# Own-token statistics in a chain apart from the halo's, and a separate order table for each engine

## The chip, the cores and the metric

The kernel runs on all 8 cores of one Trainium2 chip. Each core takes 256 of the 2048 tokens and works alone; there is no traffic between cores. The time is that of the slowest core, in microseconds (us) of device time. The engines of a core are TensorE (PE in the profile, PEld its weight loads), VectorE (DVE), ScalarE (ACT), GpSimd (POOL) and SyncE (SP), which here only issues DMAs. Each engine runs its own instructions in the order in which they are written, and waits on semaphores.

## The reference

One residual layer of an encoder, in float32: RMSNorm, one input projection, sliding-window attention (window of two chunks of 64 tokens, 16 query heads on 2 key/value heads, sinks, ALiBi, RMS-normed q and k), cross-attention of 4 heads into 256 memory tokens, a SiLU gate, and one output projection.

```python
u = rms_norm(x, norm_g) @ w_in            # [q 1024 | k 128 | v 128 | memory q 256 | gate 1280]
q, k = rms_norm(q per head), rms_norm(k per head)
logits = q k^T / 8 - slope * |i - j + 64|         # own chunk and the one before
m = max(max(logits), sink)
p = exp(logits - m) / (sum(exp(logits - m)) + exp(sink - m))
y_mix = p v                                # 16 heads
mk, mv = split(rms_norm(mem) @ mem_w_kv);  mk = rms_norm(mk per head)
y_mem = softmax(rms_norm(memory q) mk^T / 8) mv
out = x + ([y_mix | y_mem] * silu(u_gate)) @ w_out
```

Two norms lie in a row: the token's own (1/r over 1024 features) and the per-head one over 64 columns of the product.

## The kernel before, in words

A core has 256 own tokens (two tiles of 128) and a halo of 64 tokens, the chunk before its first, of which it needs only k and v. All matmuls take float32 operands split in two rounded parts (a "hi" part and the rest, "lo"), with three passes (hi hi, lo hi, hi lo). ScalarE writes the hi part of a weight unit (`unit_hi`, L507), VectorE the lo part (`unit_lo`, L678; unit 13's by GpSimd, L483). There are 36 weight units of 128x1024 in the stages KV (k, v, memory q), Q0, Q1 (queries of the two groups), MEM (memory's k, v), G0, G1, G2 (gates) and OUT; they run in the order `ORDER`: KV and Q0 interleaved, then Q1, G0, MEM, G1, G2, OUT. SyncE loads unit j once unit j - 5 has its lo part (L402), in one queue with the token rows `x_tok` (L420, L422), the halo's rows (L424) and the memory.

The unscaled tokens go into the product, so the token's norm is applied afterwards. Its chain: ScalarE squares and sums the raw token rows (`token_stats`, L540; columns 0 and 1 for own tokens, 2 for the halo, 3 and 4 for the memory), VectorE adds epsilon (`token_variances`, L711 and L713), GpSimd takes the power -1/2 (L455, all three columns in one instruction). For the heads: ScalarE squares the product (L608), VectorE sums (L816) and adds the token's variance times epsilon (L831, for the halo L835 and L837), GpSimd takes the power (L468, for the halo L471), VectorE writes the scaled rows `u_norm` (L856) and counts `evac_done`. Then TensorE transposes them (L975, in `take_turn`), and ScalarE and VectorE bring the transposes to `kT`, `mq` and `qT` (L629, L632, L640, L885). The values take the token's norm alone, hi on ScalarE (L545), lo on VectorE (L717).

**What sets the order.** The main loop is counted in half-steps q, 0 to 143: one 512-column step for one token tile. In Q1 a half-step is three matmuls of 512 columns (L1087), in G0 six of 256 (L1120). Tables of the form `{half-step: item}` say at which q TensorE does its extra work: `KEYS_AT` (transposes of the normed keys and memory queries of tile 0 and 1), `HALO_AT`, `Q_AT`, `R_AT`, `QK_AT` (attention scores of a unit, L959, L969), `T_AT` (transposes of its probabilities), `PV_AT` (times values, L986, L996). Q1 is q 32 to 47, G0 48 to 63, MEM 64 to 79, G1 80 to 95, G2 96 to 103, OUT from 104. Before the change VectorE, ScalarE and GpSimd run the same count q, behind a written prologue, and find their work at fixed distances from TensorE's tables (`q - 2 in QK_AT`) or in tables of their own in the same count. Until half-step 58 all transposes pass through one PSUM bank, `LONE_BANK`: each waits until the last one's reader has freed it.

Of the kernel before, what the change touches and what calls it, by code (L numbers as in the profile page):

```python
# [1227 lines left out]
```

## Time and profile before

| what | value |
|---|---|
| median of 3 runs | 152.85 us (152.83 to 163.61) |
| profiled execution, its own time | 152.44 us |
| its span on the slowest core, core 2 | 150.6 us |
| spans of the 8 cores | 148.8 to 150.6 us |
| busy on core 2: PE, DVE, ACT, POOL | 138.3, 117.5, 101.6, 39.7 us |
| moved by DMA | 25.06 MB, mean 166 GB/s |

A busy share is an average over stages; what counts is where TensorE, the busiest engine, stands still or runs at a lower clock, and who ends its wait. In the timelines "[3.63 <-DVE u_norm L856]" behind a row means that the engine stood idle for 3.63 us before it and that this instruction of VectorE released it. The clock column is TensorE's granted clock as a share of full speed: 1.00 is 2.4 GHz, 0.50 is 1.2 GHz.

### The profile page before, as it was taken

The numbers are of one execution on the slowest core, as the hardware profiler recorded it, in microseconds if no ns is written. First come the engines' busy times: TensorE is split into PE (matmuls) and PEld (weight loads), VectorE is DVE, ScalarE is ACT, GpSimd is POOL, SyncE is SP. The second block draws the span as 40 slices with busy tenths as digits, with TensorE's granted clock in tenths as the row PEclk, the third lists the DMA queues.
The fourth block names the chain that finished last, engine by engine and source line by source line (L and its number), as shares of the span: only waits on it lengthen the run. The fifth ranks groups of instructions, "written<-read, shape, count | busy, mean of one in ns | idle before, by whom it ended". The sixth has DMA issues, their size and how long they took to land.

```text
span 150.6 us, 2337 instructions; the slowest of 8 cores (148.8 to 150.6 us)
## 1 busy us (share of the span) xinstructions
PE 138.3 (92%) x783; PEld 117.9 (78%) x783; DVE 117.5 (78%) x263; ACT 101.6 (67%) x216; POOL 39.7 (26%) x38
## 2 busy tenths in 40 slices
PE   6779799997399989999999999998999999999992
PEld 6656577885378789999877789998899888888881
DVE  0358697956998776978997897899999999895343
ACT  3376466889472696999997968848957958772100
POOL 1000000006849040152212204194214268200000
PEclk9999999999758999999999999999999999999999
DMA  5899999999999854030444344052344215300025
GB/s 103 210 308 289 309 325 333 292 247 364 363 314 252 237 177 139 10 129 0 147 136 139 111 170 141 4 188 90 139 141 134 91 55 157 126 0 0 0 93 186
DMA packets 8586, 25.06 MB, mean 166 GB/s; under 512 B 1216, under 2 KB 1984, under 8 KB 8576
## 3 DMA queue, kind: packets, MB, share of 16 engines
q1 hardware_dynamic: 8576, 24.93, 52.9%
q8 instruction: 6, 0.10, 0.3%
q14 instruction: 4, 0.03, 0.2%
HBM read 23.87 MB, written 1.05 MB: 165 GB/s over the span
## 4 chain that ended last, share of the span: by engine, by line
PE 64%; DMA 13%; DVE 11%; SPq 5%; issue 3%; POOL 2%; ACT 1%; DVEq 0%; POOLq 0%; ACTq 0%
PE acc L1120 16%; PE acc L1102 15%; PE acc L1087 8%; PE turn L1087 7%; DMA u_norm<-in_halo 7%; DMA raw<-in_w 6%; PE turn L975 5%; PE sc L959 5%; DVE w_split L678 3%; PE acc L1146 3%; PE turn L986 2%; SPq L413 2%; PE sc L969 1%; PE turn L996 1%; DVE u_norm L856 1%
## 5 line engine op out<-in xcount | busy, mean ns | idle before, releaser
L678 DVE TENSOR_TENSOR w_split<-raw,w_split 128x1024 fp32r<-128x1024 f32 x34 | 42.6, 1257 | 5.4 <-ACT w_split L507 4.9
L507 ACT ACTIVATE w_split<-raw 128x1024 fp32r<-128x1024 f32 x35 | 36.5, 1053 | 7.9 <-DMA raw<-in_w 7.8
L1120 PE MATMUL acc<-xn,w_split 128*128 128x256 f32 x240 | 33.2, 288 | 0.0
L1120 PEld LDWEIGHTS acc<-xn,w_split 128*128 128x128 f32 x240 | 30.4, 191 | 1.1
L1075 PE MATMUL acc<-w_split,xn 128*128 128x512 f32 x96 | 24.8, 400 | 3.1 <-ACT w_split L513 1.9
L478 POOL TENSOR_TENSOR p_score<-p_score,rinv 128x512 f32<-128x512 f32 x12 | 14.4, 1203 | 39.8 <-DVE rinv L786 39.8
L1102 PE MATMUL acc<-w_split,y_split 128*128 128x512 f32 x96 | 23.6, 395 | 0.0
L1075 PEld LDWEIGHTS acc<-w_split,xn 128*128 128x128 f32 x96 | 17.1, 188 | 8.3 <-ACT w_split L513 2.4
L1102 PEld LDWEIGHTS acc<-w_split,y_split 128*128 128x128 f32 x96 | 17.5, 188 | 3.4
L578 ACT ACTIVATE p_score<-p_score,nmax 128x129 f32<-128x129 f32 (+1 forms) x40 | 16.4, 414 | 3.9 <-DVE nmax L757 3.9
L1087 PE MATMUL turn<-w_split,xn 128*128 128x512 f32 x48 | 14.4, 459 | 0.0
L468 POOL TENSOR_TENSOR ur<-uvar,half 128x8 f32<-128x8 f32 (+1 forms) x8 | 12.6, 1585 | 6.5 <-DVE uvar L831 6.0
L1087 PE MATMUL acc<-w_split,y_split 128*128 128x512 f32 x48 | 13.5, 409 | 0.0
L1087 PEld LDWEIGHTS turn<-w_split,xn 128*128 128x128 f32 x48 | 10.7, 229 | 2.4
L757 DVE CUSTOM_DVE_ANT_0 p_score<-sc,alibi_sb,nsnk 128x128 f32<-128x128 f32 x32 | 9.4, 347 | 3.1 <-PE sc L959 2.9
L559 ACT ACTIVATE pT<-turn 128x512 fp32r<-128x512 f32 x12 | 7.1, 594 | 4.1 <-PE turn L975 3.9
L1087 PEld LDWEIGHTS acc<-w_split,y_split 128*128 128x128 f32 x48 | 8.4, 188 | 1.8
L455 POOL TENSOR_TENSOR xr<-xvar,half 128x3 f32<-128x3 f32 x1 | 0.9, 853 | 33.8 <-DVE xvar L711 33.8
L774 DVE TENSOR_TENSOR y<-turn,y_lows 64x256 f32<-64x256 f32 x20 | 8.3, 414 | 1.8 <-ACT y_lows L555 1.6
L959 PE MATMUL sc<-kT,qT 64*128 64x128 f32 x64 | 9.2, 285 | 0.0
L555 ACT ACTIVATE y_lows<-turn 64x512 f32<-64x512 f32 x10 | 5.9, 594 | 4.9 <-PE turn L986 2.4
L959 PEld LDWEIGHTS sc<-kT,qT 64*128 64x128 f32 x64 | 7.7, 187 | 1.8 <-issue 1.3
(102 smaller groups left out, 193.1 us busy)
## 6 DMA issues: line engine op xcount, KB each, us to landing
raw<-in_w SPq DMA_DIRECT2D x35, 512.0 KB, 5.3
x_tok<-in_x SPq DMA_DIRECT2D x2, 512.0 KB, 10.5
y<-in_memT SPq DMA_DIRECT2D x4, 256.0 KB, 9.8
gate<-in_mem SPq DMA_DIRECT2D x2, 512.0 KB, 8.5
gate<-in_xT SPq DMA_DIRECT2D x3, 320.0 KB, 9.2
out<-x_tok SPq DMA_DIRECT2D x3, 256.0 KB, 2.1
raw<-in_w SPq DMA_DIRECT2D x2, 256.0 KB, 5.1
u_norm<-in_halo SPq DMA_DIRECT2D x1, 256.0 KB, 10.1
```

The costliest lines, as they stand in the source:

```text
L468: pool.tensor_tensor(ur[:, st[1], 0:n], uvar[:, st[1], 0:n], half[:, 0:n], ALU.pow).then_inc(u_r, 1)
L478: pool.tensor_tensor(p, p, rinv[:, r, 0:segs].unsqueeze(2).to_broadcast([P, segs, 512 // segs]), ALU.mult).then_inc(p_norm, 1)
L507: act.activation(ws[:, j % W_RING, 0, :], raw[:, j % RAW_RING, :], ACT.Copy).then_inc(w_hi, 1)
L578: last = act.activation(part, part, ACT.Exp, bias=nmax[:, r, s:s + 1], scale=-1.0, accum_out=den[:, r, s:s + 1])
L678: dve.tensor_tensor(ws[:, j % W_RING, 1, :], raw[:, j % RAW_RING, :], ws[:, j % W_RING, 0, :].bitcast(F32), ALU.subtract).then_inc(w_lo, 1)
L757: last = dve.tensor_tensor_reduce(score_parts(u)[:, s, 0:width], sc[:, cols], add, -1.0, first, ALU.add, ALU.min, nmax[:, r, s:s + 1])
L774: last = dve.tensor_tensor(dst, hi, lo, ALU.add)
L959: last = pe.matmul(sc[:, s * P:(s + 1) * P], qT[rows, c, 2 * s:2 * s + 2, :].rearrange("p a b -> p (a b)"), keys, start=True, stop=True)
L1075: last = pe.matmul(stage_bank[acc_bank(n, tile)][:], x_part(k, a, slice(tile * P, (tile + 1) * P)), weights(n, b, slice(0, 512)), start=(k ...
L1087: last = pe.matmul(bank[:], tok, weights(n, b, slice(0, 512)), start=(k == 0 and (a, b) == PASSES[0]), stop=(k == KT - 1 and (a, b) == PAS ...
L1102: last = pe.matmul(bank[:], ys[:, k, a, t * P:(t + 1) * P], weights(n, b, slice(0, 512)), start=(k == 0 and (a, b) == PASSES[0]), stop=Fal ...
L1120: last = pe.matmul(bank[:, j * TOK:(j + 1) * TOK], weights(n, b, slice(first_col + j * P, first_col + (j + 1) * P)), x_part(k, a, slice(0, ...
```

## The change

The line of own tokens is split from the halo's: `xvar`, `xeps` and `xr` are computed for columns 0 and 1 as soon as these two sums are there, and for column 2 in separate instructions later. The halo's values (hi part) get their own place. All engines get tables of their own: VectorE counts 88 slots, ScalarE 67, GpSimd 19, each with its items in its own order, and the prologues become table entries. TensorE keeps its 144 half-steps with new places for the extra work. SyncE's order is the same. The tables are long; here are those that the argument speaks of (what the names hold is told above).

```diff
-QK_AT = {53: 0, 57: 1, 62: 2, 68: 3, 72: 4, 78: 5, 81: 6, 90: 7, 97: 8, 102: 9, 105: 10, 111: 11}
-T_AT = {62: 0, 64: 1, 71: 2, 76: 3, 82: 4, 88: 5, 91: 6, 100: 7, 107: 8, 111: 9, 115: 10, 121: 11}
-PV_AT = {69: 0, 73: 1, 78: 2, 86: 3, 89: 4, 95: 5, 98: 6, 105: 7, 119: 9, 128: 11}
-KEYS_AT = {36: 0, 42: 1}
-HALO_AT = 48
-Q_AT = {47: (0, 0), 49: (0, 1), 65: (1, 0), 66: (1, 1)}
+QK_AT = {56: 0, 61: 1, 65: 2, 68: 3, 74: 4, 78: 5, 89: 6, 95: 7, 103: 8, 107: 9, 112: 10, 115: 11}
+T_AT = {66: 0, 67: 1, 74: 2, 81: 3, 85: 4, 95: 5, 97: 6, 107: 7, 114: 8, 116: 9, 119: 10, 123: 11}
+PV_AT = {73: 0, 79: 1, 83: 2, 90: 3, 96: 4, 102: 5, 103: 6, 112: 7, 120: 9, 128: 11}
+KEYS_AT = {41: 0, 45: 1}
+Q_AT = {50: (0, 0), 53: (0, 1), 69: (1, 0), 70: (1, 1)}
+HALO_AT, R_AT = 49, 60
...
+EXP_AT = {29: 0, 31: 1, 34: 2, 39: 3, 40: 4, 45: 5, 48: 6, 50: 7, 56: 8, 58: 9, 59: 10, 62: 11}
+X_STATS_AT = {11: 0, 13: 1, 15: 2}
+HALO_SQUARE_AT, VALUES_AT, HALO_VALUES_AT, MEM_VALUES_AT = 15, 17, 19, 46
+ACT_SLOTS = 67
...
+NORM_AT = {19: (KV, 0), 20: (KV, 1), 24: (Q0, 0), 25: (Q0, 1), 30: (Q1, 0), 38: (Q1, 1), 59: (MEM, 0), 64: (MEM, 1)}
+BIAS_AT = {5: 2, 7: 1, 28: 0}
+X_VAR_AT, HALO_X_VAR_AT, MEM_X_VAR_AT, HALO_SUM_AT = 13, 16, 34, 11
+R_DIAG_AT, RBC_AT, LAST_PROD_AT = 16, 38, 85
+DVE_SLOTS = 88
...
-            for q in range(GROUPS):
+            for q in range(POOL_SLOTS):
                 if q == X_POWER_AT:
                     pool.wait_ge(x_var, 1)
-                    pool.tensor_tensor(xr[:, 0:3], xvar[:, 0:3], half[:, 0:3], ALU.pow).then_inc(x_r, 1)
+                    pool.tensor_tensor(xr[:, 0:2], xvar[:, 0:2], half[:, 0:2], ALU.pow).then_inc(x_r, 1)
+                if q == HALO_X_POWER_AT:
+                    pool.wait_ge(x_var, 2)
+                    pool.tensor_tensor(xr[:, 2:3], xvar[:, 2:3], half[:, 0:1], ALU.pow).then_inc(x_r, 1)
...
-                    values_hi(vE[64:128, 0, :, 0:HD], h_raw[64:128, P:2 * P], xr[64:128, 2:3], 1)
+                if q == HALO_VALUES_AT:
+                    values_hi(vE[64:128, 0, :, 0:HD], h_raw[64:128, P:2 * P], xr[64:128, 2:3], 2)
...
-                if q == X_POWER_AT - 1:
-                    token_variances(slice(0, 3), 3, 1)
+                if q == X_VAR_AT:
+                    token_variances(slice(0, 2), 2, 1)
...
+                if q == HALO_X_VAR_AT:
+                    token_variances(slice(2, 3), 3, 2)
...
-                if q == VALUES_AT:
+                if q == HALO_VARIANCE_AT:
                     dve.wait_ge(h_sq, 1)
...
+                    dve.wait_ge(x_eps, 2)
```

How the instructions move, at three places. TensorE from the first half-step of Q1 (`turn<-w_split,xn`, three matmuls per half-step) to the middle of G0 (`acc<-xn,w_split`, six per half-step), before:

```order
L1087 MATMUL turn<-w_split,xn 128x512 x12
L975 MATMUL turn<-ident,u_norm 128x128 x3
L1087 MATMUL turn<-w_split,xn 128x512 x18
L975 MATMUL turn<-ident,u_norm 128x128 x3
L1087 MATMUL turn<-w_split,xn 128x512 x15
L975 MATMUL turn<-ident,u_norm 128x128 x4
L1087 MATMUL turn<-w_split,xn 128x512 x3
L975 MATMUL turn<-ident,halo_k 128x128
L1120 MATMUL acc<-xn,w_split 128x256 x6
L975 MATMUL turn<-ident,u_norm 128x128 x4
```

and in the changed kernel:

```order
L1111 MATMUL turn<-w_split,xn 128x512 x27
L999 MATMUL turn<-ident,u_norm 128x128 x3
L1111 MATMUL turn<-w_split,xn 128x512 x12
L999 MATMUL turn<-ident,u_norm 128x128 x3
L1111 MATMUL turn<-w_split,xn 128x512 x9
L1144 MATMUL acc<-xn,w_split 128x256 x6
L999 MATMUL turn<-ident,halo_k 128x128
L1144 MATMUL acc<-xn,w_split 128x256 x6
L999 MATMUL turn<-ident,u_norm 128x128 x4
L1144 MATMUL acc<-xn,w_split 128x256 x18
L999 MATMUL turn<-ident,u_norm 128x128 x4
```

The first keys' transposes (x3) stand behind 27 matmuls of Q1 instead of 12, the second behind 12 more instead of 18; the halo's stands ahead of both query transposes (x4) instead of between them.

VectorE around the token variance (`xvar`), from the lo parts of units 8 and 9, before:

```order
L678 TENSOR_TENSOR w_split<-raw,w_split 128x1024 x2
L711 TENSOR_SCALAR xvar<-xss 128x3
L713 TENSOR_SCALAR xeps<-xvar 128x3
L793 TENSOR_SCALAR gn<-gn 128x2
L794 TENSOR_SCALAR nsnk<-snk 128x8
L831 TENSOR_SCALAR uvar<-uss,xeps 128x8 x2
L816 TENSOR_REDUCE uss<-tmp 128x8
L831 TENSOR_SCALAR uvar<-uss,xeps 128x8
```

and in the changed kernel, from the lo parts of units 7 and 8:

```order
L709 TENSOR_TENSOR w_split<-raw,w_split 128x1024 x2
L722 TENSOR_SCALAR xvar<-xss 128x2
L724 TENSOR_SCALAR xeps<-xvar 128x2
L814 TENSOR_SCALAR gn<-gn 128x2
L815 TENSOR_SCALAR nsnk<-snk 128x8
L854 TENSOR_SCALAR uvar<-uss,xeps 128x8 x2
L709 TENSOR_TENSOR w_split<-raw,w_split 128x1024
L839 TENSOR_REDUCE uss<-tmp 128x8
L722 TENSOR_SCALAR xvar<-xss 128x1
L724 TENSOR_SCALAR xeps<-xvar 128x1
L921 TENSOR_SCALAR y_lows<-ident,xr 128x128 x2
L858 TENSOR_REDUCE uss<-halo_hi 64x2
```

The own variance stands one weight unit earlier; the halo's has its own two instructions, and the diagonal of token norms (`y_lows<-ident`, formerly at half-step 53) comes right behind.

VectorE from the first normed rows of KV (`u_norm`) on, before:

```order
L717 SCALAR_TENSOR_TENSOR v_odd<-acc,xr,v_odd 128x2x64
L856 TENSOR_TENSOR u_norm<-acc,ur 128x128
L856 TENSOR_TENSOR u_norm<-acc,ur 128x256
L678 TENSOR_TENSOR w_split<-raw,w_split 128x1024
L717 SCALAR_TENSOR_TENSOR v_odd<-acc,xr,v_odd 128x2x64
L856 TENSOR_TENSOR u_norm<-acc,ur 128x128
L856 TENSOR_TENSOR u_norm<-acc,ur 128x256
L717 SCALAR_TENSOR_TENSOR v_even<-y_lows,xr,v_even 64x2x64
L872 TENSOR_TENSOR halo_k<-y_lows,ur 64x128
L876 CAST v_even<-v_odd 64x512
L878 CAST v_even<-v_odd 64x256
L678 TENSOR_TENSOR w_split<-raw,w_split 128x1024
```

and in the changed kernel, from the lo part of unit 10:

```order
L709 TENSOR_TENSOR w_split<-raw,w_split 128x1024
L728 SCALAR_TENSOR_TENSOR v_odd<-acc,xr,v_odd 128x2x64
L880 TENSOR_TENSOR u_norm<-acc,ur 128x128
L880 TENSOR_TENSOR u_norm<-acc,ur 128x256
L839 TENSOR_REDUCE uss<-tmp 128x8
L728 SCALAR_TENSOR_TENSOR v_odd<-acc,xr,v_odd 128x2x64
L880 TENSOR_TENSOR u_norm<-acc,ur 128x128
L880 TENSOR_TENSOR u_norm<-acc,ur 128x256
L709 TENSOR_TENSOR w_split<-raw,w_split 128x1024
L909 SCALAR_TENSOR_TENSOR mq<-turn,gn,mq 64x2x128 x2
L823 SCALAR_TENSOR_TENSOR y_split<-y,gx_x,y_split 128x256
L854 TENSOR_SCALAR uvar<-uss,xeps 128x8
```

Unit 10's lo part moved ahead of the first normed rows, the halo's rows and the copies to `v_even` moved behind, and the first reader of the keys' transposes (`mq`) follows unit 11 at once.

## Rows read from the trace of the kernel before

**Rows 1.** Spans and mean granted TensorE clock of two cores.

```profile
core 2: 150.6 us, clock 0.977
...
core 5: 148.8 us, clock 0.989
```

**Rows 2.** The page, part 2, core 2: tenths in 40 slices of 3.77 us.

```profile
PEclk9999999999758999999999999999999999999999
DMA  5899999999999854030444344052344215300025
```

**Rows 3.** TensorE's timeline, core 2: start, length, instruction, [idle before].

```profile
33.71 2.88 PE L1087 MATMUL turn<-w_split,xn 128*128 128x512 f32 x12
40.23 0.87 PE L975 MATMUL turn<-ident,u_norm 128*128 128x128 f32 x3 [3.63 <-DVE u_norm L856]
40.75 6.91 PE L1087 MATMUL turn<-w_split,xn 128*128 128x512 f32 x18
47.50 0.49 PE L975 MATMUL turn<-ident,u_norm 128*128 128x128 f32 x3
47.74 3.69 PE L1087 MATMUL turn<-w_split,xn 128*128 128x512 f32 x15
51.27 0.60 PE L975 MATMUL turn<-ident,u_norm 128*128 128x128 f32 x4
...
53.42 0.30 PE L975 MATMUL turn<-ident,halo_k 128*128 128x128 f32 x1 [0.86 <-issue]
...
54.28 0.60 PE L975 MATMUL turn<-ident,u_norm 128*128 128x128 f32 x4
```

**Rows 4.** The same stretch of TensorE's timeline on core 5.

```profile
34.29 2.88 PE L1087 MATMUL turn<-w_split,xn 128*128 128x512 f32 x12
39.85 0.52 PE L975 MATMUL turn<-ident,u_norm 128*128 128x128 f32 x3 [2.67 <-DVE u_norm L856]
...
45.43 0.55 PE L975 MATMUL turn<-ident,u_norm 128*128 128x128 f32 x3 [0.95 <-DVE mq L885]
...
52.27 0.60 PE L975 MATMUL turn<-ident,u_norm 128*128 128x128 f32 x4
```

**Rows 5.** The chain of waits, core 2: start, length, engine and line.

```profile
34.75 0.18 DVE xvar L711
...
35.07 0.85 POOL xr L455
35.92 1.62 POOL ur L468
```

**Rows 6.** ScalarE's timeline, core 2.

```profile
30.40 1.06 ACT L540 ACTIVATE p_score<-x_tok 128x1024 f32<-128x1024 f32 x1
...
33.57 1.06 ACT L540 ACTIVATE p_score<-u_norm 64x1024 f32<-64x1024 f32 x1
...
37.45 0.40 ACT L545 ACTIVATE v_even<-y_lows,xr 64x128 fp32r<-64x128 f32 x1
...
49.26 1.06 ACT L507 ACTIVATE w_split<-raw 128x1024 fp32r<-128x1024 f32 x1
```

**Rows 7.** VectorE's timeline, core 2.

```profile
38.48 0.69 DVE L816 TENSOR_REDUCE uss<-tmp 128x8 f32<-128x512 f32 x1
39.20 0.35 DVE L717 SCALAR_TENSOR_TENSOR v_odd<-acc,xr,v_odd 128x128 fp32r<-128x128 f32 x1
39.47 0.61 DVE L856 TENSOR_TENSOR u_norm<-acc,ur 128x128 f32<-128x128 f32 x2
40.00 1.22 DVE L678 TENSOR_TENSOR w_split<-raw,w_split 128x1024 fp32r<-128x1024 f32 x1
...
44.78 0.98 DVE L885 SCALAR_TENSOR_TENSOR mq<-turn,gn,mq 64x256 fp32r<-64x256 f32 x2
```

**Rows 8.** GpSimd's timeline, core 2.

```profile
40.22 2.48 POOL L468 TENSOR_TENSOR ur<-uvar,half 128x8 f32<-128x8 f32 x1 [0.43 <-DVE u_norm L856]
```

**Rows 9.** Core 2 by stretch: length; PE, PEld, DVE, ACT, POOL busy; clock, DMA share, GB/s.

```profile
40.00:142.20 102.20, 100.48 (x614) 87.81 (x615) 88.53 (x212) 76.00 (x178) 34.27 (x24) 0.97 0.39 124
56.00:142.00 86.00, 85.38 (x547) 75.29 (x546) 75.14 (x188) 66.09 (x163) 25.71 (x20) 1.00 0.30 99
```

More of the change, by code:

```diff
@@ L79 @@
+R_DIAG_AT, RBC_AT, LAST_PROD_AT = 16, 38, 85
+DVE_SLOTS = 88
+POWER_AT = {0: (KV, 0), 1: (KV, 1), 2: (Q0, 0), 3: (Q0, 1), 4: (Q1, 0), 5: (Q1, 1), 10: (MEM, 0), 12: (MEM, 1)}
+P_NORM_AT = {5: 0, 6: 1, 7: 2, 8: 3, 9: 4, 10: 5, 11: 6, 14: 7, 15: 8, 16: 9, 17: 10, 18: 11}
+POOL_LO_AT = {3: 13}
+PROD_AT = {12: 0, 13: 1, 16: 2, 18: 3}
+X_POWER_AT, HALO_X_POWER_AT, MEM_POWER_AT, HALO_POWER_AT = 0, 2, 6, 2
+POOL_SLOTS = 19
+POOL_UNITS = sorted(POOL_LO_AT.values())
 TURN_BANKS = 3
@@ L339, in y_turn, with p_turn, keys_turn, q_turn @@
             return turn_place(PV_AT, u), "y"
+        def p_turn(u):
+            return turn_place(T_AT, u), "p"
+        def keys_turn(t):
+            return turn_place(KEYS_AT, t), "keys"
+        def q_turn(g, t):
+            return turn_place(Q_AT, (g, t)), "q"
+        def mk_turn(t):
+            return turn_place(MK_AT, t), "mk"
         def wait_x(eng, k):
@@ L718, in values_lo @@
                                          op1=ALU.subtract).then_inc(v_lo, 1)
-            for q in range(GROUPS):
+            for q in range(DVE_SLOTS):
                 if q in Z_AT:
@@ L759, in _ @@
                     last.then_inc(sc_neg, 1)
-                if q - 2 in PV_AT:
-                    u = PV_AT[q - 2]
-                    bank = bank_of((q - 2, "y"))
+                if q in Y_ADD_AT:
+                    u = Y_ADD_AT[q]
+                    bank = bank_of(y_turn(u))
                     dve.wait_ge(y_half, PV_UNITS.index(u) + 1)
@@ L786, in _ @@
                     dve.reciprocal(rinv[:, r, 0:segs], den[:, r, 0:segs]).then_inc(p_rinv, 1)
-                if q in LO_AT and LO_AT[q] not in POOL_UNITS:
+                if q in X_LO_AT:
+                    x_split_lo(X_LO_AT[q])
+                if q in FIRST_LO_AT:
+                    half_unit = FIRST_LO_AT[q]
+                    cols = slice(half_unit * 512, (half_unit + 1) * 512)
+                    dve.wait_ge(w_hi, hi_count(0, half_unit))
+                    dve.tensor_tensor(ws[:, 0, 1, cols], raw[:, 0, cols], ws[:, 0, 0, cols].bitcast(F32),
+                                      ALU.subtract).then_inc(w_lo, 1)
+                if q in BIAS_AT:
+                    alibi_bias(BIAS_AT[q])
+                if q in LO_AT:
                     unit_lo(LO_AT[q])
-                if q == X_POWER_AT - 1:
-                    token_variances(slice(0, 3), 3, 1)
+                if q == X_VAR_AT:
+                    token_variances(slice(0, 2), 2, 1)
                     dve.wait_ge(const_full, 64)
```

214 lines of the change are left out of this document (94 added, 120 removed).

## The prediction

> **What bounds the kernel now.** I read the page first, then TensorE's timeline, then the engines that release it. TensorE is the busiest engine, and from 56 us to its last wait for inputs it works 85.38 of 86 us at full clock [rows 9], so nothing can be saved there except by starting that stretch earlier. The clock line of the page has one dent, slices 11 to 13, 38 to 49 us [rows 2]. TensorE's timeline says why: it stands still for 3.63 us before the transposes of the first keys (half-step 36), until VectorE has written `u_norm`, and then the next 18 matmuls last from 40.75 to 47.50, 6.75 us, where 15 later ones take 3.53 (47.74 to 51.27), that is 0.706 us per half-step of three [rows 3]. At that pace the 18 would take 4.24. The granted clock there is the lower level, 1.2 GHz, behind an idle stretch of 3.63 us. On core 5 the same idle is 2.67 us and the clock does not fall, but the second keys wait 0.95 us for the shared bank, which `mq` frees late [rows 4]. A third wait of 0.86 us stands before the halo's transpose on core 2, behind the first query transposes in the same bank [rows 3].
>
> How much is in it? From the first Q1 matmul to the second query transposes the needed work is 16 half-steps x 0.706 = 11.3 us, two key transposes of 0.24 (47.50 to 47.74), the first queries' four at 4/3 of that, 0.32, and halo plus one half-step of G0, 0.86 (53.42 to 54.28): 13.0 us [rows 3]. Core 2 takes 54.28 - 33.71 = 20.6, so 7.6 too many; core 5 takes 52.27 - 34.29 = 18.0, so 5.0 too many [rows 3, 4]. Is such a loss carried to the end? Core 2 is 2.0 us behind core 5 at that point, and its span is 1.8 us longer [rows 1, 3, 4]: about nine tenths. If all of it went, core 2 would end at 150.6 - 7.6 = 143.0 and core 5 at 148.8 - 5.0 = 143.8, so the **floor** for the slowest core is 143.8.
>
> **The change, part by part.**
>
> *Own statistics.* Before, the own tokens' power waits for the halo's sum: ScalarE sums the second own tile from 30.40 and the halo from 33.57, VectorE's `xvar` follows at 34.75 [rows 5, 6]. Without the halo `xvar` can start at 30.40 + 1.06 + 0.2 (reading the accumulator) = 31.7, 3.1 us earlier. GpSimd then has `ur` of tile 0 at 31.7 + 0.3 + 0.85 + 1.62 = 34.5 instead of 37.5 [rows 5]. But the first key rows gain less than that. `v_odd` stands ahead of them on VectorE and needs ScalarE's values, which in the new order follow the halo's rows, its square (0.3), unit 10, two squares and one memory part (0.5, new here). ScalarE takes 37.45 - 33.57 = 3.9 us for the old list [rows 6]; with both additions the values are ready near 38.4. Unit 10's lo part, now ahead of the rows, is ready by 38.1 and is not later than this. `v_odd` and the two `u_norm` take 0.8 [rows 7]: 39.3 against 40.1 now. So the split itself brings 0.8 us; GpSimd's chain stops being what ends it.
>
> *The added instructions.* One power on one column for GpSimd, two one-column operations for VectorE. No row shows a power of one column: it costs at most the three columns' 0.85, at least 0 if hidden. It stands behind both own powers, and the next power waits for `evac_done` anyway, so it is hidden; I take 0, upper end 0.85. The two small VectorE operations are 0.18 each or less [rows 5] and wait at 36 us, where VectorE has room. The same power of 8 columns took 1.62 once and 2.48 another time, while VectorE ran weight splits [rows 5, 8]. If both own powers were stretched so, `ur` of tile 0 would be at 35.4, still 3 us early, and the sum stays. The Trainium skill, GPSIMD Engine Reference, Key points, says that GpSimd shares its SBUF interfaces with VectorE and contends with VectorE instructions that have two SBUF inputs, as the weight splits have; by that rule every move of GpSimd's work beside such a split costs, and the whole sum would be about 1 us worse, which lies inside my range.
>
> *Keys five half-steps later.* TensorE now has 9 half-steps of Q1 before the first keys: 33.71 + 9 x 0.706 = 40.1 on core 2, 40.6 on core 5, against rows that are ready at 39.3. This is the larger part: 5 x 0.706 = 3.5 us of cover. The idle of 3.63 goes, and with it the lower clock (2.5 us in the 18 matmuls, 0.3 in the transposes, 40.23 to 40.75 against 0.24) [rows 3].
>
> *What is late next.* Behind 39.3 VectorE does a sum (0.6 net), tile 1's value and rows (0.8), unit 11 (1.15), and then at once the keys' reader `mq` (0.98) [rows 7]: unit 11 at 41.9, `mq` at 42.9. TensorE wants unit 11 at 40.1 + 0.24 + 3 x 0.706 = 42.4 and the bank for the second keys at 43.1. Before, other rows and copies lay between, which is why core 5 waited 0.95 [rows 4, 7]. The margins are 0.2 to 0.7 us: I expect two or three waits of 0.2 to 0.3, **0.7** in all. The halo's transpose now stands ahead of the queries' and three half-steps lie between the two query transposes, so the 0.86 goes.
>
> *Moved onto VectorE's full stretch.* The first bias product and the diagonal (0.4), formerly in idle time, now run between 36 and 52 us; the bias is as large as a weight split, 1.2 [rows 7]. The copies `v_even` only change place. VectorE has 102.20 - 88.53 = 13.7 us idle from 40.00 to 142.20 [rows 9]. With a start 0.8 earlier, 1.2 more work and an end 5.6 earlier, 7.7 remain. That is thinner, and the carry of nine tenths costs about **0.7** of the 6.8 us beyond what the cores' difference has shown.
>
> *DMAs.* SyncE's order is unchanged; a load waits for a lo part that comes at the same time or earlier (unit 10's: 38.1 instead of 41.2). The DMA engines are full until 49 us [rows 2], but ScalarE takes unit 14 at 49.26 with no wait for its load [rows 6], and in the new schedule it needs it at about 50. So 0.
>
> *Sum.* Slowest span 143.8 + 0.7 + 0.7 = 145.2, 5.4 less than 150.6. The profiled execution took 152.44, which is 0.4 under the median of 152.85: 147.0 by its own scale, 147.4 by the median's. I take **147.1**. Lower end: no new wait, full carry and the 0.6 us of TensorE's later idle gone too [rows 9]: 143.2 + 1.84 = 145.0.
>
> **The rivals.**
>
> *A. VectorE and ScalarE become the bound later.* TensorE is stretched again between 56 and 130 us by waits for scores, transposes or lo parts. For it: VectorE is 87% busy from 40 on and must become 92% [rows 9], with exact order in each queue. Against: the cores already span 2 us of head start and carry it. Half of the 5.4 comes back: 150.6 - 2.7 + 1.84 = 149.7, or 150.1 by the median.
>
> *B. The keys are late still.* Everything on VectorE behind `v_odd` hangs on ScalarE's values, two engines in order. If the values are 2 us later (40.4), TensorE waits 1.5 to 2 us at half-step 41; below the 2.67 us of core 5, so with full clock. 147.1 + 2 = 149.1.
>
> *C. Slower.* Place: VectorE before the first scores (half-step 56). Scores, exponentials and norms form a loop over three engines whose order is now written per engine; the first bias product, the second Q1 statistics and units 14 and 15 stand ahead of the first scores on VectorE, and the memory's row sums (two of 1.25 us by [rows 6]) ahead of the first exponentials on ScalarE. If one late item holds such a queue, everything behind it is late. Price: VectorE's idle time, which has to shrink to 7.7, must exceed 13.7 + 0.8 - 1.2 = 13.3 us before the result is worse than now; with one idle stretch of TensorE like the 3.63, its clock cost of 2.8 comes on top. At 16 us idle: 152.4 + 2.7 = 155.1. For it speaks only that every margin is below 1 us.
>
> *D. The change does not do what it says*: the halo still ends the own chain, because its rows stand ahead of the values on ScalarE, and TensorE merely waits at another half-step. Then 152.5. Against: 5 half-steps of cover exist in any case.
>
> *E.* Denser matmuls lower the clock on a die. The rows say no: from 56 to 142 us TensorE works 99% of the time at 1.00 [rows 9]. The Trainium skill, TensorE: Matmul & The Clock Gate, Seeing it yourself, has a peak-current limit for a die with three cores in dense matmuls, 13/16 of the clock; by it the 100 us after 40 would take some 23 us more, an estimate by that page. Chance 0.01.
>
> **How the numbers follow.** Forecast (145.0 to 148.3) 0.60; A (148.3 to 150.5) 0.20; B 0.10; C 0.04; D 0.05; E 0.01. The range 144.8 to 150.2 holds the forecast, B and most of A, and leaves out C, D, E and a tail of A. About 2% is what a measurement of this kernel can tell from no change, so faster means under 149.8: forecast, B and three quarters of A, 0.85. Same: the rest of A, D and half of C (which I let reach from 153 to 158), 0.12. Slower (over 155.9): the other half of C and E, 0.03.
>
> **What would show it.** Right: in the profile of the changed kernel the clock line has no dent at 38 to 49 us; 27 matmuls of Q1 stand in a row and the idle before the first keys is under 0.5 us; `xvar` of two columns starts near 31.7, ahead of the halo's sum; GpSimd's first `ur` ends near 34.5 but `u_norm` is written near 39.3, released by ScalarE's values; the second query transposes start near 47.5 instead of 54.28; TensorE stays over 98% busy until its last stretch. Wrong: `DVE u_norm` again as the releaser of a long wait (B, D), or small waits of TensorE that sum to over 2 us behind 56 us (A), above all for `w_split`, `mq`, `pT` or `p_score`; a digit below 9 in the clock line (C, E).

## The result and the profile after

The changed kernel took **145.33 us** (median of 4 runs, 144.83 to 146.81) against 152.85 us of the kernel before in the same comparison (152.83 to 153.83 in three executions): ratio 0.949, 95% interval [0.937, 0.962], 7.5 us faster. A fourth execution before took 163.61 us; in executions of that kind whose cores are on record, two or four of the eight ran at a mean clock of 0.82 to 0.88, and they are left out of every ratio, mean and time below. The forecast was 147.1 with the range 144.8 to 150.2.

The page, busy lines and clock; then two cores' spans and clocks:

```profile
PE 135.2 (95%) x783; PEld 117.1 (82%) x783; DVE 113.6 (80%) x265; ACT 101.0 (71%) x216; POOL 37.8 (26%) x39
...
PEclk9995999999999999999999999999999999999999
```

```profile
core 1: 142.9 us, clock 0.988
core 2: 142.4 us, clock 1.000
```

The dent of [rows 2] at 38 to 49 us is gone. The one left is slice 4, 10.7 to 14.3 us, behind a wait of core 1 for its first weights, outside the change. The profiled execution took 145.41 us.

TensorE's timeline, core 1, the stretch of [rows 3, 4] (start, length, instruction, [idle before]):

```profile
34.23 6.29 PE L1111 MATMUL turn<-w_split,xn 128*128 128x512 f32 x27
40.35 0.49 PE L999 MATMUL turn<-ident,u_norm 128*128 128x128 f32 x3
40.60 3.00 PE L1111 MATMUL turn<-w_split,xn 128*128 128x512 f32 x12
43.44 0.50 PE L999 MATMUL turn<-ident,u_norm 128*128 128x128 f32 x3
...
47.06 0.33 PE L999 MATMUL turn<-ident,halo_k 128*128 128x128 f32 x1 [0.36 <-DVE mq L909]
...
47.97 0.66 PE L999 MATMUL turn<-ident,u_norm 128*128 128x128 f32 x4
48.38 2.40 PE L1144 MATMUL acc<-xn,w_split 128*128 128x256 f32 x18
50.62 0.60 PE L999 MATMUL turn<-ident,u_norm 128*128 128x128 f32 x4
```

Ahead of both key transposes nothing is in brackets: no idle. One wait is left, 0.36 us for the shared bank (0.24 to 0.36 on cores 1, 3, 4 and 5). On cores 0, 2, 6 and 7 TensorE's matmul rows show no wait at all, but its weight loads do, for VectorE's lo parts of units 10 and 11 (core 2):

```profile
38.71 0.53 PEld L1111 LDWEIGHTS turn<-w_split,xn 128*128 128x128 f32 x3 [0.27 <-DVE w_split L709]
...
42.13 0.53 PEld L1111 LDWEIGHTS turn<-w_split,xn 128*128 128x128 f32 x3 [0.25 <-DVE w_split L709]
```

They count: from the first Q1 matmul to the first query transposes core 1 takes 13.74 us, that is 13.4 without its bank wait, and core 2 takes 14.19. So 0.3 to 0.4 us are lost on six cores and 0.8 on cores 0 and 2 (6 and 7 wait for unit 11 alone). Core 1 by stretch, columns as in [rows 9]:

```profile
40.00:56.00 16.00, 15.64 (x108) 14.06 (x107) 14.50 (x29) 13.66 (x23) 8.36 (x5) 1.00 0.78 266
56.00:136.00 80.00, 80.00 (x502) 70.17 (x501) 69.77 (x182) 61.90 (x155) 23.98 (x20) 1.00 0.33 106
```

TensorE works 80.00 of 80 us at 1.00, the 2.4 GHz level, on eight cores at once. VectorE around the first keys' rows, then ScalarE's two sums and values, then GpSimd:

```profile
32.00 0.17 DVE L722 TENSOR_SCALAR xvar<-xss 128x2 f32<-128x2 f32 x1
...
36.00 0.15 DVE L722 TENSOR_SCALAR xvar<-xss 128x1 f32<-128x1 f32 x1 [0.49 <-ACT p_score L563]
...
37.50 1.22 DVE L709 TENSOR_TENSOR w_split<-raw,w_split 128x1024 fp32r<-128x1024 f32 x1
38.75 0.35 DVE L728 SCALAR_TENSOR_TENSOR v_odd<-acc,xr,v_odd 128x128 fp32r<-128x128 f32 x1
39.02 0.61 DVE L880 TENSOR_TENSOR u_norm<-acc,ur 128x128 f32<-128x128 f32 x2
```

```profile
30.82 1.06 ACT L563 ACTIVATE p_score<-x_tok 128x1024 f32<-128x1024 f32 x1 [0.40 <-DMA x_tok<-in_x]
...
34.82 1.06 ACT L563 ACTIVATE p_score<-u_norm 64x1024 f32<-64x1024 f32 x1
...
38.04 0.62 ACT L568 ACTIVATE v_odd<-acc,xr 128x128 fp32r<-128x128 f32 x2
```

```profile
32.33 0.70 POOL L490 TENSOR_TENSOR xr<-xvar,half 128x2 f32<-128x2 f32 x1 [31.08 <-DVE xvar L722]
32.99 3.33 POOL L507 TENSOR_TENSOR ur<-uvar,half 128x8 f32<-128x8 f32 x2
36.29 0.55 POOL L494 TENSOR_TENSOR xr<-xvar,half 128x1 f32<-128x1 f32 x1
```

`xvar` now starts ahead of the halo's sum (34.82), and the power of tile 0 ends at 34.7 (half of 3.33 behind 32.99). So GpSimd no longer holds the rows. `v_odd` starts as unit 10's lo part ends (38.72), and ScalarE's values are ready at 38.66. The halo's power, one column, took 0.55 us, hidden. But the halo has not left the chain altogether. Its column of `xvar` stands ahead of unit 10 in VectorE's order and waits 0.49 us for the halo's sum (36.00), and from there VectorE works without a stop to `u_norm`. So it is on cores 1 and 4; on the other six VectorE works without a stop from unit 9's lo part on, which had waited for ScalarE's hi part and that for its load.

### The profile page after: what moved, and what is told of

Read it like the earlier page. It is cut to its first block, busy times and chain, and to the rows that moved or that the text cites. A ratio compares the mean times of both kernels' runs of the same rounds, so it can differ in the third digit from the quotient of the medians.

```text
span 142.9 us, 2339 instructions; the slowest of 8 cores (141.0 to 142.9 us)
## 1 busy us (share of the span) xinstructions
PE 135.2 (95%) x783; PEld 117.1 (82%) x783; DVE 113.6 (80%) x265; ACT 101.0 (71%) x216; POOL 37.8 (26%) x39
## 4 chain that ended last, share of the span: by engine, by line
PE 85%; DMA 5%; DVE 4%; ACT 3%; SPq 1%; issue 1%; DVEq 0%; ACTq 0%
PE acc L1144 20%; PE acc L1126 15%; PE acc L1099 15%; PE acc L1111 8%; PE sc L983 6%; PE turn L999 6%; DMA raw<-in_w 5%; PE turn L1111 4%; PE acc L1170 3%; PE turn L1010 3%; PE sc L993 1%; PE turn L1020 1%; PE sc L1156 1%; DVE x_tok L963 1%; DVE w_split L709 1%; ACT w_split L546 1%
## 5 line engine op out<-in xcount | busy, mean ns | idle before, releaser
L709 DVE TENSOR_TENSOR w_split<-raw,w_split 128x1024 fp32r<-128x1024 f32 x34 | 41.2, 1219 | 4.6 <-ACT w_split L546 4.5
L1099 PE MATMUL acc<-w_split,xn 128*128 128x512 f32 x96 | 25.4, 412 | 3.3 <-ACT w_split L610 2.6
L1099 PEld LDWEIGHTS acc<-w_split,xn 128*128 128x128 f32 x96 | 18.3, 198 | 7.5 <-ACT w_split L610 3.1
L517 POOL TENSOR_TENSOR p_score<-p_score,rinv 128x512 f32<-128x512 f32 x12 | 13.4, 1116 | 40.8 <-DVE rinv L797 40.8
L1126 PE MATMUL acc<-w_split,y_split 128*128 128x512 f32 x96 | 24.0, 395 | 0.0
L1111 PE MATMUL acc<-w_split,y_split 128*128 128x512 f32 x48 | 13.7, 410 | 0.0
L1111 PE MATMUL turn<-w_split,xn 128*128 128x512 f32 x48 | 11.6, 394 | 0.0
L1111 PEld LDWEIGHTS turn<-w_split,xn 128*128 128x128 f32 x48 | 8.9, 188 | 1.8
L790 DVE TENSOR_TENSOR pT<-turn,pT 128x512 fp32r<-128x512 f32 x12 | 8.2, 682 | 1.3 <-ACT pT L582 1.1
```

The source lines that it names most:

```text
L517: pool.tensor_tensor(p, p, rinv[:, r, 0:segs].unsqueeze(2).to_broadcast([P, segs, 512 // segs]), ALU.mult).then_inc(p_norm, 1)
L709: dve.tensor_tensor(ws[:, j % W_RING, 1, :], raw[:, j % RAW_RING, :], ws[:, j % W_RING, 0, :].bitcast(F32), ALU.subtract).then_inc(w_lo, 1)
L1099: last = pe.matmul(stage_bank[acc_bank(n, tile)][:], x_part(k, a, slice(tile * P, (tile + 1) * P)), weights(n, b, slice(0, 512)), start=(k ...
L1111: last = pe.matmul(bank[:], tok, weights(n, b, slice(0, 512)), start=(k == 0 and (a, b) == PASSES[0]), stop=(k == KT - 1 and (a, b) == PAS ...
L1126: last = pe.matmul(bank[:], ys[:, k, a, t * P:(t + 1) * P], weights(n, b, slice(0, 512)), start=(k == 0 and (a, b) == PASSES[0]), stop=Fal ...
```

## The experiments

The slowest core's time wavers by up to 2 us from run to run. In one execution of the changed kernel the cores start Q1 between 31.9 and 34.2 us, and from there to the end they take 108.7 to 109.4. **The mean of the eight cores' spans**, averaged over a kernel's runs, moves less (141.9 to 142.3 in the changed kernel's runs, 149.1 to 150.9 in those of the kernel before) and is shown beside the time. The experiments ran in three comparisons. The kernel before stands at 149.35 in the one with the first four (split alone, tables without split, later places alone, first keys at 36) and at 150.1 in the others; the changed kernel was measured apart, and variants of it whose edit changed nothing stand at 142.4 to 142.7 there. Differences of mean span below are therefore good to about 0.3.

| kernel | mean span | time, us | ratio, interval |
|---|---|---|---|
| changed | 142.1 | 145.33 | 0.949 [0.937, 0.962] |
| split alone | 147.55 | 150.84 | 0.989 [0.982, 0.995] |
| tables without split | 143.65 | 146.19 | 0.959 [0.946, 0.973] |
| later places alone | 151.4 | 155.01 | 1.013 [1.003, 1.024] |
| split, first keys at 39 | 151.75 | 155.62 | 1.019 [1.013, 1.024] |
| changed, first keys at 38 | 143.9 | 148.00 | 0.969 [0.964, 0.975] |
| changed, first keys at 36 | 145.5 | 148.92 | 0.975 [0.968, 0.982] |
| changed, first keys at 34 | 148.2 | 151.75 | 0.990 [0.986, 0.993] |
| VectorE + 3.6 us | 142.4 | 145.41 | 0.951 [0.944, 0.958] |
| VectorE + 7.2 us | 144.0 | 147.00 | 0.959 [0.954, 0.965] |
| second x lo part earlier | 142.7 | 145.78 | 0.952 [0.945, 0.959] |
| bias early | 142.4 | 145.28 | 0.952 [0.947, 0.958] |
| halo's transpose later | 142.5 | 146.26 | 0.958 [0.952, 0.963] |

### Which part brings it: the split, the tables, or the places?

**The split alone**, in the old order:

```diff
-                    pool.tensor_tensor(xr[:, 0:3], xvar[:, 0:3], half[:, 0:3], ALU.pow).then_inc(x_r, 1)
+                    pool.tensor_tensor(xr[:, 0:2], xvar[:, 0:2], half[:, 0:2], ALU.pow).then_inc(x_r, 1)
+                if q == HALO_X_POWER_AT:
+                    pool.wait_ge(x_var, 2)
+                    pool.tensor_tensor(xr[:, 2:3], xvar[:, 2:3], half[:, 0:1], ALU.pow).then_inc(x_r, 1)
...
-VARIANCE_AT = {31: (KV, 0), 32: (KV, 1), ...
+VARIANCE_AT = {27: (KV, 0), 28: (KV, 1), ...
+X_VAR_AT, HALO_X_VAR_AT, HALO_X_POWER_AT = 27, 33, 35
```

> The kernel before with the split alone: own-token variance (2 columns) and own head variances at VectorE's slot 27 instead of 30 to 32, the halo's column in instructions of its own at slot 33, GpSimd's halo power apart; all other places as before. My theory: xvar starts near 31.7, GpSimd's first ur ends near 34.5, and now ScalarE's values (36.8 to 37.5) release the key rows: u_norm near 38.3 instead of 39.5. The idle before the first keys falls from 3.6 to about 2 us on the profiled core, short enough for the clock to stay at 1.00: gain about 1.8 us plus 2.8 us of clock where it fell, some 3.5 us on the slowest core, ratio 0.977. The prediction's figure of 0.8 us for the split (taken in the new order) would give a ratio of 0.995, and a theory by which the split is the whole change 0.95.

Measured: mean span 1.8 less, ratio 0.989, between both. TensorE's timeline, core 1:

```profile
37.87 0.52 PE L982 MATMUL turn<-ident,u_norm 128*128 128x128 f32 x3 [1.10 <-DVE u_norm L863]
38.14 4.36 PE L1094 MATMUL turn<-w_split,xn 128*128 128x512 f32 x18
43.45 0.55 PE L982 MATMUL turn<-ident,u_norm 128*128 128x128 f32 x3 [0.94 <-DVE mq L892]
```

Counted from the start of Q1, `u_norm` starts after 4.1 us (mean of the cores; 5.95 before, 5.2 in the changed kernel). The idle ahead of the first keys fell from 2.7 to 4.9 us (mean 3.8) to 1.0 to 3.5 (mean 2.0), and on six cores the clock stayed up. But `mq`, behind a weight split and four copies, now ends too late for the second transposes on six cores, 0.93 to 0.97 us.

**The tables without the split** (one power for three columns, the own variances behind the halo's sum):

```diff
-X_VAR_AT, HALO_X_VAR_AT, MEM_X_VAR_AT, HALO_SUM_AT = 13, 16, 34, 11
+X_VAR_AT, MEM_X_VAR_AT, HALO_SUM_AT = 16, 34, 11
-VARIANCE_AT = {13: (KV, 0), 14: (KV, 1), ...
+VARIANCE_AT = {16: (KV, 0), 17: (KV, 1), ...
...
```

> The changed kernel with the split undone: one variance of 3 columns at VectorE's slot 16 behind the halo's sum, one power of 3 columns, own head variances at slots 16 and 17, Q0's first sum at 17, the diagonal at 20. My theory (the tables and the later keys carry the change): VectorE's third head variance waits for GpSimd's first ur near 38.8 and stands ahead of unit 10, so VectorE runs about 1.4 us late; TensorE waits 0.5 to 1.5 us around the keys and the halo, the clock stays: 1 to 2 us slower than the changed kernel, ratio to before about 0.96. Theory that the split removes the wait: xvar 4 us later, idle of 3 us or more with the clock down again: 5 us slower, ratio 0.985.

Measured: 5.7 of mean span less than the kernel before, 1.5 more than the changed one. VectorE, then TensorE, core 7:

```profile
38.89 0.23 DVE L848 TENSOR_SCALAR uvar<-uss,xeps 128x8 f32<-128x8 f32 x1 [0.67 <-POOL ur L503]
39.03 1.22 DVE L705 TENSOR_TENSOR w_split<-raw,w_split 128x1024 fp32r<-128x1024 f32 x1
```

```profile
40.30 0.98 PE L1104 MATMUL turn<-w_split,xn 128*128 128x512 f32 x3 [1.28 <-DVE w_split L705]
```

GpSimd's late power holds VectorE's queue, and what TensorE then misses is not the keys but unit 10's lo part behind it: 0.5 to 1.3 us on each core, once more 0.2 four half-steps on. So the split is worth 1.5 to 1.8 us either way, the tables 5.5 to 5.7.

**Later places in the old, common table:**

```diff
-KEYS_AT = {36: 0, 42: 1}
-HALO_AT = 48
-Q_AT = {47: (0, 0), 49: (0, 1), ...
-NORM_AT = {34: (KV, 0), 35: (KV, 1), 40: (Q0, 0), 42: (Q0, 1), ...
+KEYS_AT = {41: 0, 45: 1}
+HALO_AT = 49
+Q_AT = {50: (0, 0), 52: (0, 1), ...
+NORM_AT = {34: (KV, 0), 35: (KV, 1), 44: (Q0, 0), 48: (Q0, 1), ...
```

> The kernel before with TensorE's places alone moved: keys at half-steps 41 and 45, halo 49, first queries 50 and 52; because VectorE and ScalarE follow at fixed distances, Q0's norms had to move too, from 40 and 42 to 44 and 48. No split. My theory: 3.5 us more of Q1 stand ahead of the first keys, the rows come at 40.1 as before: idle under 0.5 us there, no dent in the clock, but the keys' readers and the first query transposes come later on VectorE and ScalarE and cost 1 to 3 us in small waits before half-step 56. Gain 3 to 5 us, ratio 0.97 to 0.98. Rival: without its own order VectorE only moves the wait to the second keys and the queries: ratio over 0.99.

Measured: slower, by 2.0 of mean span (ratio 1.013, interval just clear of 1); the theory missed, the rival's mechanism is there. TensorE, core 6:

```profile
39.92 0.96 PE L1087 MATMUL turn<-w_split,xn 128*128 128x512 f32 x3 [2.15 <-DVE w_split L678]
...
45.59 0.55 PE L975 MATMUL turn<-ident,u_norm 128*128 128x128 f32 x3 [1.30 <-DVE mq L885]
...
52.21 0.66 PE L975 MATMUL turn<-ident,u_norm 128*128 128x128 f32 x4 [2.46 <-DVE kT L892]
```

The wait only moved: VectorE has unit 10's lo part behind the first rows that are late, so TensorE stops there (1.8 to 3.4 us). Three further waits arose. The one for `mq` (0.15 to 1.47 us, on five cores) is explained by the next run. The one for `kT` (2.46, on every core) stands ahead of the first query transposes: the halo's transpose holds the shared bank, and its reader stands on VectorE behind two sums and two variances of Q1 (51.88 on core 6). The third, 0.5 to 1.2 us for `qT`, stands ahead of the first scores on seven cores.

**The split and later first keys**, still in the common table:

```diff
-KEYS_AT = {36: 0, 42: 1}
+KEYS_AT = {39: 0, 42: 1}
```

> The kernel before with the own statistics split (as in the first experiment) and the first keys' transposes three half-steps later (39), every other place old. Theory: VectorE's old order decides, not TensorE's place. In the split-alone run the first keys' reader mq stands behind a weight split and four copies and ends at 43.4 us (core 1), and the second transposes need its bank; so with later first keys the idle of 1.1 before the first transposes goes and comes back before the second ones. Nothing is gained but the lower clock on the cores where the idle was over 2.6: 150.4, ratio 0.984 to 0.989. Rival: cover counts as such, three half-steps hide the mean idle of 2.0 us: 149.0 or less, ratio 0.975.

Measured: 4.2 of mean span more than the split alone. Both were wrong. TensorE, then VectorE, core 1:

```profile
38.97 0.52 PE L982 MATMUL turn<-ident,u_norm 128*128 128x128 f32 x3 [1.52 <-DVE u_norm L863]
39.25 2.42 PE L1094 MATMUL turn<-w_split,xn 128*128 128x512 f32 x9
46.28 0.90 PE L982 MATMUL turn<-ident,u_norm 128*128 128x128 f32 x3 [4.61 <-DVE mq L892]
```

```profile
45.25 0.98 DVE L892 SCALAR_TENSOR_TENSOR mq<-turn,gn,mq 64x256 fp32r<-64x256 f32 x2
```

In the old program the reader of the transposes stands at `q - 2 in KEYS_AT`: moving TensorE's place by three half-steps moved `mq` too, behind another weight split and normed rows; it ended at 46.2 instead of 43.4, although Q1 had started 1.4 us earlier on this core, and TensorE stood still 4.61 or 4.62 us on every core. So the common count was itself a restraint. TensorE could not go later without its readers going later, and the tables of its own let VectorE take `mq` at once behind unit 11.

### Is the cover needed, and what does the clock cost?

Three kernels are the changed one with TensorE's first key place alone set back:

```diff
-KEYS_AT = {41: 0, 45: 1}
+KEYS_AT = {38: 0, 45: 1}
```

> The changed kernel with the first keys' transposes at half-step 38 instead of 41. At 36 TensorE stood still for 2.65 us on every core, at 38 it should be 2.65 - 2 x 0.706 = 1.24 us, without a lower clock. Theory: an idle microsecond there is carried in full and the rest of the price at 36 and 34 was the clock: 145.3 + 1.2 = 146.5, ratio 0.957. Rival 1 (slack behind it absorbs it): 145.3 to 145.7, ratio 0.950 to 0.952. Rival 2 (moved keys hurt in other ways, as the 3.6 us at 36 for 2.65 of idle may say): 147.5 or more, ratio 0.963.

With `KEYS_AT = {36: 0, 45: 1}`:

> The changed kernel with the first keys' transposes back at half-step 36 (41 before this edit), nothing else. TensorE comes there at 34.2 + 4 x 0.706 = 37.1, the rows are ready at 39.6: it waits 2.5 us, the clock stays at 1.00 as on core 5 before (2.67 us), and the later 0.36 goes. My theory: 2.2 us slower than the changed kernel, ratio to before 0.964. If the cover were worth little, ratio 0.95; if the clock falls as well, 0.98.

With `KEYS_AT = {34: 0, 45: 1}`:

> The changed kernel with the first keys' transposes at half-step 34. TensorE comes there at 35.7 and waits until 39.6: 3.9 us. My theory, from the cores of the kernel before: behind an idle of 3.5 us or more the clock falls to 1.2 GHz for some matmuls, which cost 2.8 us: 3.9 + 2.8 - 0.4 = 6.3 us slower than the changed kernel, ratio to before 0.99. If the dent was not the idle's doing: 3.5 us slower, 0.973.

Measured: mean spans 1.8, 3.4 and 6.1 longer, times 2.7, 3.6 and 6.4. The idle ahead of the first transposes, mean of the cores, was 1.77 (1.29 to 2.56), 2.69 (2.65 to 2.90) and 4.75 us (4.0 to 5.6). At 38 I had expected 1.24. Cores 3 and 4 show it (1.29 and 1.30). On the other six VectorE works without a stop from unit 9's lo part to the rows, which end 6.4 us after the start of unit 9's hi part on each of them, and ScalarE had waited 0.2 to 1.4 us for that unit's load. So the rest is a load that came late.

What an idle microsecond costs is read best from the first Q1 matmul to the end of the span, where the start of Q1 no longer counts. Core 1 of the changed kernel takes 108.67 there, that is 108.3 without its wait of 0.36. The mean of the cores is 108.96 in the changed kernel and 110.51, 112.42 and 115.25 at 38, 36 and 34, so 2.2, 4.1 and 6.9 above 108.3. The idle is 1.77, 2.69 and 4.75 of that, and the matmuls behind it last 0.4, 1.4 and 2.1 longer (mean of the cores) than those at full clock. Together that is 2.2, 4.1 and 6.9: the idle is carried whole, and the lower clock comes on top. The two extremes at 38 are cores 3 and 2:

```profile
40.48 0.52 PE L999 MATMUL turn<-ident,u_norm 128*128 128x128 f32 x3 [1.29 <-DVE u_norm L880]
40.76 5.05 PE L1111 MATMUL turn<-w_split,xn 128*128 128x512 f32 x21
```

```profile
40.51 0.52 PE L999 MATMUL turn<-ident,u_norm 128*128 128x128 f32 x3 [2.31 <-DVE u_norm L880]
40.79 6.67 PE L1111 MATMUL turn<-w_split,xn 128*128 128x512 f32 x21
```

Core 3 takes 109.66 from Q1 to its end, core 2 112.24: 2.6 more, for 1.0 more of idle and 1.6 more in the 21 matmuls. TensorE with the first keys at 36, core 5, and the same on core 7:

```profile
38.52 0.87 PE L999 MATMUL turn<-ident,u_norm 128*128 128x128 f32 x3 [2.67 <-DVE u_norm L880]
39.05 7.61 PE L1111 MATMUL turn<-w_split,xn 128*128 128x512 f32 x27
```

```profile
38.22 0.52 PE L999 MATMUL turn<-ident,u_norm 128*128 128x128 f32 x3 [2.65 <-DVE u_norm L880]
```

The 27 matmuls take 7.61 us on core 5, 6.29 in the changed kernel: 1.3 us lost to the 1.2 GHz level (up to 1.7 on other cores). Seven cores lost the clock for a while after an idle of 2.65 to 2.90 us, core 7 after 2.65 did not.

### How full is VectorE? The two allowances

```diff
+FILL_AT = (40, 45, 51, 57, 60, 72)
...
+                if q in FILL_AT:
+                    n = 8 * FILL_AT.index(q)
+                    dve.tensor_reduce(fill[:, n:n + 8], heads(bias[:, 0, 0:4, :].rearrange("p a b -> p (a b)")), AX.X, ALU.add)
```

> The changed kernel with 6 extra sums of 512 columns on VectorE (0.6 us each, 3.6 in all, results unused) between 62 and 105 us. My theory: VectorE has about 9.5 us idle from 48 to 134 us, these fit: under 0.7 us slower. Rival A of the prediction (VectorE about to be the bound): 2.5 to 3.6 us slower.

With `FILL_AT = (36, 40, 42, 45, 46, 51, 54, 56, 58, 60, 69, 76)`:

> The same with 12 extra sums, 7.2 us in all, between 58 and 115 us. My theory: of 9.5 us idle most is used up; TensorE begins to wait for scores and lo parts: 1.5 to 4 us slower than the changed kernel. Rival A: 7 us. No bound at all: under 0.7.

Measured: six cost 0.3 of mean span at most, twelve 1.9. With six, each core takes 75.7 us from its first scores to a stretch of 24 matmuls of OUT (from 128 to 129 us), as in the changed kernel, so there they cost nothing; VectorE still had 8.6 us idle from 40 to 136 us. With twelve TensorE, core 4, has a wait that all cores show (0.60 or 0.61), and VectorE there is at its limit:

```profile
102.63 0.66 PE L1004 MATMUL turn<-ident,u_norm 128*128 128x128 f32 x4 [0.60 <-DVE pT L792]
```

```profile
100.00:110.00 10.00, 9.91 (x26) 1.00 0.06 12
```

From 56 to 136 us TensorE loses 0.78 (79.22 of 80 busy), and core 5 takes 77.1 us from its first scores to that stretch of OUT. So at these places VectorE has slack for more than 3.6 us, and rival A begins between 3.6 and 7.2.

**The bias product and the diagonal back at early places:**

```diff
-BIAS_AT = {5: 2, 7: 1, 28: 0}
-R_DIAG_AT, RBC_AT, LAST_PROD_AT = 16, 38, 85
+BIAS_AT = {5: 2, 7: 1, 9: 0}
+R_DIAG_AT, RBC_AT, LAST_PROD_AT = 31, 38, 85
```

> The changed kernel with the first bias product and the diagonal back at early places of VectorE's order, outside the stretch from 36 to 52 us. Tests the term 'moved onto VectorE's full stretch', for which the prediction allowed 0.7. Theory (TensorE never waits for VectorE in that stretch, but for 0.36 us on half of the cores): no change, ratio to the kernel before 0.949 +- 0.004. Rival (the stretch is so full that 1.2 us of work there costs): 0.3 to 0.7 us faster than the changed kernel, ratio 0.945 or lower.

Measured: 145.28 us, no change. What was moved onto VectorE cost nothing.

**The last small waits:**

```diff
-Q_AT = {50: (0, 0), 53: (0, 1), 69: (1, 0), 70: (1, 1)}
-HALO_AT, R_AT = 49, 60
+Q_AT = {51: (0, 0), 53: (0, 1), 69: (1, 0), 70: (1, 1)}
+HALO_AT, R_AT = 50, 60
```

> The changed kernel with the halo's transpose at half-step 50 and the first query transposes at 51. The wait of 0.33 to 0.36 us for the bank that mq frees, seen on about half of the cores before the halo's transpose, should go; TensorE then has no wait from 34 us to its last stretch. Theory: at most 0.35 us faster than the changed kernel, ratio 0.947 to 0.950, not to be told from it. Rival: the first query transposes, now 3 us before the second ones and the scores at 56, come too late for the first scores: 0.5 us or more slower.

Measured: the bank wait is gone on all eight cores, and all eight have a new one at the first scores, as on core 1:

```profile
52.47 1.13 PE L983 MATMUL sc<-kT,qT 64*128 64x128 f32 x8 [0.28 <-ACT qT L671]
```

It is the rival's wait at a smaller size, and nothing is won. At the other end of the kernel a wait of 0.58 us for the second x tile's lo part (VectorE `xn`) stands near 10 us on most cores:

```diff
-X_LO_AT = {0: 0, 2: 1, 3: 2, 4: 3, 5: 4, 6: 5, 8: 6, 9: 7}
+X_LO_AT = {0: 0, 1: 1, 3: 2, 4: 3, 5: 4, 6: 5, 8: 6, 9: 7}
```

> The changed kernel with one item of VectorE's opening put back as before the change: the second token block's lo part ahead of the second half unit's lo part. In the changed kernel TensorE waits 0.58 to 0.60 us for it near 9 to 10 us on every core looked at. My theory: 0.6 us faster than the changed kernel if the weights keep up afterwards, 0 to 0.3 if a later load absorbs it. Nothing is slower.

Measured: the wait is gone on all eight cores, and the span is not shorter (142.7). TensorE waits for later weights instead, which come by DMA. No version beat the changed kernel beyond what can be measured.

## Why the prediction was right, and where it missed

**The direction and the bound: right.** TensorE bounds the kernel, the loss stood ahead of 56 us, and it is gone. From the first Q1 matmul to the end of the span core 2 went from 116.9 to 109.1 us, core 5 from 114.5 to 108.7, that is 7.8 and 5.8 less; the prediction counted 7.6 and 5.0 too many, and 0.6 of TensorE's later idle.

**The split, 0.8: right as a net, by two terms.** `u_norm` was forecast near 39.3 and stood at 39.02; from Q1's start it is 0.76 us earlier (mean of the cores). But the split alone made it 1.85 earlier; the new order spends 1.1 of it on unit 10's lo part ahead of the rows. That is a good trade, since TensorE needs this part first. What releases the rows is told inexactly: it is VectorE's own queue, with unit 10 as its last item, and ScalarE's values are ready 0.06 us before it. And the halo's sum, which was to leave the chain, still starts that queue on cores 1 and 4 (36.00). Rival D's mechanism is there in part; it costs nothing, since TensorE comes for the rows at 40.35.

**Keys five half-steps later: right, and incompletely told.** The cover was there, no idle, no lower clock. In the old common table the same move costs time: what made it work was VectorE's order beside it.

**The new waits, 0.7: right in kind, somewhat too much.** The bank cost 0.24 to 0.36 us on four cores. The wait for unit 11, which I had named, came at weight loads on cores 0, 2, 6 and 7, and one for unit 10 on cores 0 and 2. Cores 0 and 2 lose 0.8 in all, the others 0.3 to 0.4, core 1, the slowest, among them.

**Incomplete carry, 0.7: wrong.** Carry was full: with the first keys set back, idle and lower clock come back whole at the end. This step failed twice. It priced a thin rest of idle time on VectorE at 0.7, but with six fills VectorE had 8.6 us idle, near the 7.7 that I had counted, and lost 0.3 at most. And it took VectorE's work as given, 88.5 us plus 1.2. But its busy time fell from 117.5 to 113.6 us. It is as low in the new tables without the split (113.3) and stays up in the old ones (117.5 with the split, 116.9 with later places), and 11.7 us were idle from 40 to 136. The two groups that shrank most, before and then after (line, form, count, busy us, mean ns):

```profile
L678 DVE TENSOR_TENSOR w_split<-raw,w_split 128x1024 fp32r<-128x1024 f32 x34 | 42.6, 1257 | 5.4 <-ACT w_split L507 4.9
...
L928 DVE TENSOR_TENSOR y_split<-y,y_split 128x512 fp32r<-128x512 f32 x5 | 4.5, 902 | 0.0
```

```profile
L709 DVE TENSOR_TENSOR w_split<-raw,w_split 128x1024 fp32r<-128x1024 f32 x34 | 41.2, 1219 | 4.6 <-ACT w_split L546 4.5
...
L952 DVE TENSOR_TENSOR y_split<-y,y_split 128x512 fp32r<-128x512 f32 x5 | 3.4, 682 | 0.0
```

One of each was stretched in the kernel before, beside GpSimd's products (VectorE, then GpSimd, core 2):

```profile
123.98 2.02 DVE L678 TENSOR_TENSOR w_split<-raw,w_split 128x1024 fp32r<-128x1024 f32 x1
125.93 1.78 DVE L928 TENSOR_TENSOR y_split<-y,y_split 128x512 fp32r<-128x512 f32 x1
```

```profile
123.64 3.52 POOL L490 TENSOR_TENSOR y<-y,gate 128x512 f32<-128x512 f32 x2
```

2.02 against 1.22 and 1.78 against 0.68: 1.9 us for two instructions. Two more such meetings, at 85.02 and 92.69, cost 0.5 and 0.6, so 3.0 of the 3.9 us. The same four stand in the traces of the split alone and of the later places alone, and none in those of the changed kernel and of the tables without the split. In each of the four a GpSimd product was running when VectorE's instruction began. Where VectorE's began first, GpSimd's was stretched instead (VectorE, then GpSimd, core 2; such a product alone takes 1.04):

```profile
121.57 1.20 DVE L678 TENSOR_TENSOR w_split<-raw,w_split 128x1024 fp32r<-128x1024 f32 x1
```

```profile
121.73 1.94 POOL L478 TENSOR_TENSOR p_score<-p_score,rinv 128x512 f32<-128x512 f32 x1 [1.43 <-DVE rinv L786]
```

The Trainium skill, GPSIMD Engine Reference, Key points, says that GpSimd shares its SBUF interfaces with VectorE and contends with VectorE instructions of two SBUF inputs; the weight split and `y_split` are such, and these rows agree. The prediction used that rule for GpSimd's powers alone, as a possible loss of 1 us; there it cost nothing in the changed kernel (3.33 for two powers, 1.67 each, beside a weight split at 33.60, which took 1.23). Its effect was on VectorE, and a gain, as in the new order these meetings do not occur.

**The scale, 1.84 between span and time: mis-sized by 0.65.** The time outside the slowest span is 1.8 us in every run of the kernel before and of the two variants without the split (1.76 to 1.89), and 2.2 to 2.6 in all with it but the one with twelve fills (1.9). It goes with the split's instructions more than with the order, and the twelve fills do not fit even that. What it is I can't tell: the profile shows nothing outside the span. So slowest span 142.9 instead of 145.2 (2.3 less) and 2.5 instead of 1.84 made 145.4 instead of 147.0. Of the 2.3, the carry is 0.7, TensorE's later idle, which is gone (80.00 of 80 us against 79.4), 0.6, and the waits 0.3; the rest is not placed.

**Markers.** No dent at 38 to 49 us, 27 matmuls in a row, no idle ahead of the first keys on any core, `xvar` at 32.00 (31.7; its own sum waited 0.40 for a load), the power done at 34.7 (34.5), TensorE at 100%: as told. Wrong: the second query transposes "near 47.5". That was the end of a count in the old order; in the new they stand behind four half-steps of G0 more, and came at 50.62.

**Rivals.** B relied on full clock below 2.67 us of idle. With the first keys at 36 the clock fell on five cores after 2.65 or 2.66, and at 38 on two after 2.31 and 2.56. E: in the profiled execution eight cores worked 80.00 of 80 us at 1.00. The Trainium skill, TensorE: Matmul & The Clock Gate, Seeing it yourself, has a limit of 13/16 once three cores of a die run dense matmuls. Here the measurement decides: that execution shows no such limit.

## What to carry to other kernels

When engines share one count, moving one engine's place moves what reads it too; price a move only after writing down what then stands ahead of the reader. A late item cannot be covered by a later place on TensorE alone: what stands behind the item in its own queue is late next, and TensorE stops there. When an order changes, recount the other engine's busy time rather than carry it over: instructions that met GpSimd's before may no longer do so. And matmul rows without idle are not yet free of waits: look at the weight loads, and compare the same stretch on two cores.
